# A hybrid pooling, RWKV-7 and mixture-of-experts layer: front reordered, expert loop split and its matmuls reordered

### Which function is being tuned?

```python
def trunk_layer(x, mod, shift_fn, s0_f, s0_b, lp):
    shift1, scale1, gate1, shift2, scale2, gate2 = mod
    hn = rmsnorm(x, lp['norm_mix_w']) * (1.0 + scale1) + shift1
    proj = hn @ lp['w_in']
    merge = jax.nn.sigmoid(proj[..., OFF_MERGE:] + lp['b_merge'])
    y_pool = pool_branch(proj[..., :OFF_R], lp['pool_w'], lp['pool_scale']) @ lp['w_pool_out']
    y_rwkv, sf, sb = rwkv_branch(proj[..., OFF_R:OFF_MERGE], shift_fn, s0_f, s0_b, lp)
    y_rwkv = y_rwkv @ lp['w_rwkv_out']
    mixed = (merge[..., :D_MODEL] * y_pool + merge[..., D_MODEL:] * y_rwkv) @ lp['w_o']
    x = (x + gate1 * mixed).astype(x.dtype)
    hn2 = rmsnorm(x, lp['norm_ffn_w']) * (1.0 + scale2) + shift2
    x = (x + gate2 * moe(hn2, lp)).astype(x.dtype)
    return x, sf, sb

def moe(h, lp):
...
    for e in range(N_EXPERTS):
        gu = xt @ lp['expert_w_gu'][e] + lp['expert_b_gu'][e]
        glu = jnp.minimum(gu[:, :D_FF], SWIGLU_LIMIT)
        lin = jnp.clip(gu[:, D_FF:], -SWIGLU_LIMIT, SWIGLU_LIMIT)
        act = glu * jax.nn.sigmoid(SWIGLU_ALPHA * glu) * (lin + 1.0)
        out = out + combine[:, e:e + 1] * (act @ lp['expert_w_down'][e] + lp['expert_b_down'][e])
```

### Which lines change?

In the front the first two R chunks are requested ahead of the small low-rank weights, and the small loads are spread between later chunks; two P chunks come ahead of the last three B chunks, and the pooling projection runs ahead of `u_mats` (4 accumulations of 8 matmuls, 13.98 us on the timeline). Three matmuls on constants are put between the last rows of modulation A. In the scan's second sequence the starting state enters through zero-padded 128-row matmuls. In the expert loop the gate columns of the last two up units come ahead of the linear columns, the gather of the next expert moves behind the transposes of the activation, its turn behind the down matmuls, and the two pairs of up-bias matmuls (rows 0 to 63 and 64 to 127 of the array, each in two column halves) stand side by side at the end. The loops of TensorE, ScalarE and SyncE run 31 fixed items and then read the item count. Small counts in a PSUM bank move from bank 4 to bank 7 (not shown).

```diff
@@ -78,10 +78,12 @@
                            ("B", 5), ("B", 6), ("R", 1), ("B", 7), ("B", 8), ("R", 4), ("B", 9), ("B", 10), ("R", 5), ("B", 11),
-                           ("B", 12), ("B", 13), ("B", 14), ("B", 15))):
+                           ("B", 12))):
         add(k[0], k[1], n % FRING)
...
         add("P", i, i)
+    for i in range(13, 16):
+        add("B", i, i - 8)
     for i, slot in enumerate((2, 3, 4, 5, 6, 7, 6, 7)):
@@ -315,7 +319,7 @@
     CUM_BANK = (4, 5, 6, 7, 4, 5, 4, 5)
-    U_BANK = ((4, 5), (6, 7), (0, 1), (4, 5))
+    U_BANK = ((4, 5), (6, 7), (4, 5), (6, 7))
     UNITS = [u for r in range(4) for u in (("R", r), ("X", r))] + [("M", m) for m in range(16)]
@@ -362,23 +366,33 @@
         rows(rows_b, 47, r128(A["norm_final_w"]), 8, "rows_b_in")
+        def next_chunk(c):
+            name_, count = freed(c)
+            sp.wait_ge(S(name_), count)
+            chunk(c)
+        next_chunk(AT["R", 6])
         sp.wait_ge(S("consts_ready"), ZEROS)
...
             sp.dma_start(a2[d][d * HS:(d + 1) * HS, :], A["iclr_a2"][0, d]).then_inc(S("lora_in"), 16)
+        next_chunk(AT["R", 7])
+        sp.dma_start(w0row, A["decay_w0"].to_broadcast([P, 2, RW])).then_inc(S("lora_in"), 16)
         sp.dma_start(gw2, A["gate_w2"][0]).then_inc(S("lora_in"), 16)
-        sp.dma_start(w0row, A["decay_w0"].to_broadcast([P, 2, RW])).then_inc(S("lora_in"), 16)
-        sp.dma_start(poolw[:], A["pool_w"][0].rearrange("g c d -> c g d")).then_inc(S("lora_in"), 16)
+        for c in range(AT["R", 7] + 1, AT["R", 3] + 1):
+            next_chunk(c)
         for d, n in enumerate(("state_fwd", "state_bwd")):
...
                              A[n][0, 0, 2 * q:2 * q + 2].rearrange("h v k -> v h k")).then_inc(S("state_in"), 16)
+        for c in range(AT["R", 3] + 1, AT["M", 0]):
+            next_chunk(c)
+        sp.dma_start(poolw[:], A["pool_w"][0].rearrange("g c d -> c g d")).then_inc(S("poolw_in"), 16)
+        for c in range(AT["M", 0], AT["PO", 0]):
+            next_chunk(c)
         sp.dma_start(rtw[:], A["router_w"][0].rearrange("(k p) e -> p k e", p=P)).then_inc(S("router_in"), 16)
         sp.dma_start(rtb[:], A["router_b"].rearrange("o e -> e o")).then_inc(S("router_in"), 16)
-        for c in range(FRING, AT["PO", 0]):
-            name_, count = freed(c)
-            sp.wait_ge(S(name_), count)
-            chunk(c)
@@ -412,14 +426,19 @@
+        def expert(it, e):
+            for u in range(NU):
+                sp.wait_ge(S("chunk_used"), it * NU + (u + 1 - NU))
+                expert_unit(e, u)
+        with sp.Fori(1, NE - 1) as it:
+            expert(it, it)
         sp.wait_ge(S("items_ready"), 1)
         n_items = sp.value_load(item[0:1, ITEMS:ITEMS + 1], min_val=NE, max_val=NE + EXTRA)
-        with sp.Fori(1, n_items) as it:
-            e = sp.value_load(item[0:1, bass.ds(it, 1)], min_val=0, max_val=NE - 1)
-            for u in range(NU):
-                sp.wait_ge(S("chunk_used"), it * NU + (u + 1 - NU))
-                expert_unit(e, u)
+        with sp.Fori(NE - 1, n_items) as it:
+            expert(it, sp.value_load(item[0:1, bass.ds(it, 1)], min_val=0, max_val=NE - 1))
@@ -518,6 +537,12 @@
+        pool.wait_ge(S("x6_mm"), 2)
+        step(g.memset(s0p, 0.0))
+        for h in range(2):
+            r = slice(h * HS, (h + 1) * HS)
+            signal(g.tensor_copy(s0p[r, :, h, :], s0t[r, :, :]), "s0p_ready", h + 1)
         pool.wait_ge(S("y_mm"), 2)
@@ -574,6 +599,10 @@
                 mod_rows("A", MC * g + r, banks[MODA_BANK[g]][:, 0:TT], "moda_mm")
+                if g and r < MC - 1:
+                    if r == 0:
+                        pe.wait_ge(S("consts_ready"), MASKS)
+                    mm(banks[6][:, :], ones[:], mqr[:].rearrange("p d k t -> p (d k t)"), start=True, stop=True)
         for g in range(2):
@@ -703,7 +732,7 @@
             pe.wait_ge(S("scan_ops_ready"), s + 1)
-            name, count = (("cum_used", 8), ("kk_ready", 1), ("raw_copied", RTILES), ("umat_ev", 2))[n]
+            name, count = (("cum_used", 8), ("kk_ready", 1), ("umat_ev", 2), ("umat_ev", 4))[n]
             pe.wait_ge(S(name), count)
@@ -731,17 +760,16 @@
-        def pool_proj():
-            pe.wait_ge(S("umat_ev"), 6)
-            for c in range(2):
-                arrived(pe, AT["P", c])
-                w = ring_in(AT["P", c])
-                for s in range(NS):
-                    for k in range(KT):
-                        last = mm(banks[s][:, 256 * c:256 * c + 256], hnT[:, k, s * T:(s + 1) * T], w[:, k, :],
-                                  start=(k == 0), stop=(k == KT - 1))
-                last.then_inc(S("pu_mm"), 1)
+        def pool_proj(c):
+            pe.wait_ge(S("raw_copied"), RTILES)
+            arrived(pe, AT["P", c])
+            w = ring_in(AT["P", c])
+            for s in range(NS):
+                for k in range(KT):
+                    last = mm(banks[s][:, 256 * c:256 * c + 256], hnT[:, k, s * T:(s + 1) * T], w[:, k, :],
+                              start=(k == 0), stop=(k == KT - 1))
+            last.then_inc(S("pu_mm"), 1)
@@ -817,16 +846,18 @@
         b_turn(2)
-        for s in range(NS):
-            for d in range(2):
-                u_mats(s, d)
+        pool_proj(0)
+        pool_proj(1)
+        u_mats(0, 0)
+        u_mats(0, 1)
         b_rows(13)
+        u_mats(1, 0)
+        u_mats(1, 1)
+        b_rows(14)
         vt_turn()
-        b_rows(14)
         b_rows(15)
...
         rk_mm()
-        pool_proj()
         merge_tile(0)
@@ -931,19 +962,18 @@
                 pe.wait_ge(S("x6_ev"), d + 3)
-            elif d == 0:
-                pe.wait_ge(S("u_ev"), 2)
-                pe.wait_ge(S("y_evac"), 1)
+            else:
+                pe.wait_ge(S("u_ev"), d + 1)
+                pe.wait_ge(S("s0p_ready"), 2)
+                if d == 0:
+                    pe.wait_ge(S("y_evac"), 1)
             for q in range(NT):
+                if s == 1:
+                    mm(banks[d][:, q * P:(q + 1) * P], qr[:, d, s, q, 0, :], s0p[:, d * NT + q, :, :].rearrange("p h v -> p (h v)"),
+                       start=True, stop=False)
                 for h in range(2):
-                    r = slice(h * HS, (h + 1) * HS)
-                    if s == 0:
-                        o = banks[d][:, (2 * q + h) * HS:(2 * q + h + 1) * HS]
-                    else:
-                        o = banks[6 * d + h][:, q * HS:(q + 1) * HS]
-                    last = mm(o, kqm(s, d)[:, h, q, 0, :], vt[:, s, (2 * q + h) * HS:(2 * q + h + 1) * HS], start=True, stop=(s == 0))
-                    if s == 1:
-                        last = mm(o, qr[r, d, s, q, 0, :], s0t[r, d * NT + q, :], start=False, stop=True)
+                    o = slice((2 * q + h) * HS, (2 * q + h + 1) * HS)
+                    last = mm(banks[d][:, o], kqm(s, d)[:, h, q, 0, :], vt[:, s, o], start=(s == 0), stop=(s == 0 or h == 1))
             last.then_inc(S("z_mm"), 1)
@@ -1184,25 +1214,30 @@
         pe.wait_ge(S("sele_ready"), 1)
-        pe.wait_ge(S("items_ready"), 1)
-        n_items = pe.value_load(item[0:1, ITEMS:ITEMS + 1], min_val=NE, max_val=NE + EXTRA)
         up_bias(L, 2)
         up_bias(G, 0)
-        with pe.Fori(0, n_items) as it:
+        def up_part(u, b, o):
+            w = ring[:, 2 * u:2 * u + 2, :]
+            for i in range(2):
+                for h in range(2):
+                    last = mm(b[h * SLOTS:(h + 1) * SLOTS, :], xg[:, 2 * (u % 2) + i, u // 2, :], w[:, i, o + h * 512:o + (h + 1) * 512],
+                              start=False, stop=(u == GU_UNITS - 1 and i == 1))
+            return last
+        def expert(it):
...
                 pe.wait_ge(S(f"slot{2 * u}_full"), it * 16 + 16 * (FRONT_USES[2 * u] + 1))
-                w = ring[:, 2 * u:2 * u + 2, :]
-                for i in range(2):
-                    for b, o in ((G, 0), (L, FF)):
-                        for h in range(2):
-                            last = mm(b[h * SLOTS:(h + 1) * SLOTS, :], xg[:, 2 * (u % 2) + i, u // 2, :], w[:, i, o + h * 512:o + (h + 1) * 512],
-                                      start=False, stop=(u == GU_UNITS - 1 and i == 1))
-                last.then_inc(S("chunk_used"), 1)
-            pe.wait_ge(S("sel_ready"), it + 2)
-            gather()
+                last = up_part(u, G, 0)
+                if u < 2:
+                    up_part(u, L, FF).then_inc(S("chunk_used"), 1)
+            last.then_inc(S("g_mm"), 1)
+            for u in range(2, GU_UNITS):
+                up_part(u, L, FF).then_inc(S("chunk_used"), 1)
             pe.wait_ge(S("pw_ready"), it + 1)
@@ -1218,8 +1253,9 @@
             last.then_inc(S("actT_done"), 1)
-            pe.wait_ge(S("xgt_ready"), it + 2)
-            gather_turn()
+            pe.wait_ge(S("sel_ready"), it + 2)
+            gather()
@@ -1232,8 +1268,9 @@
-            pe.wait_ge(S("sele_ready"), it + 2)
-            up_bias(L, 2)
+            pe.wait_ge(S("xgt_ready"), it + 2)
+            gather_turn()
```

(84 more changed lines are left out.)

### What did one profiled run look like?

The page is one execution under the profiler, slowest core; times in us unless marked ns, Lnnn a source line. Parts: engine busy times, 40 slices in busy tenths (PEclk is TensorE's granted clock), DMA queues, the critical chain, the costliest instruction groups (busy, mean ns, idle before and its releaser), DMA issues.

```text
span 1341.8 us, 17186 instructions
## 1 busy us (share of the span) xinstructions
PE 1286.1 (96%) x6853; PEld 596.2 (44%) x6853; DVE 339.9 (25%) x757; ACT 217.3 (16%) x397; POOL 31.3 (2%) x74
## 2 busy tenths in 40 slices
PE   4899899999999999999999999999999999999997
PEld 2677789977833333333333333333333333333332
DVE  0648963405232111111211111121111111211113
ACT  2232123210131111111111111111111111111112
POOL 3000120001000000000000000000000000000000
PEclk8899999979999999999999999999999999999998
DMA  9958502147549999999999999999999999999990
GB/s 333 333 194 293 179 1 64 57 141 253 228 174 427 425 427 425 424 425 424 424 423 425 426 427 424 424 427 429 428 426 426 424 423 427 424 428 428 425 426 38
DMA packets 65451, 462.42 MB, mean 345 GB/s; under 512 B 7687, under 2 KB 30894, under 8 KB 40846
## 3 DMA queue, kind: packets, MB, share of 16 engines
q1 hardware_dynamic: 63102, 457.67, 83.3%
q0 software_dynamic: 944, 3.03, 0.6%
q10 hardware_dynamic: 1376, 1.31, 0.3%
HBM read 460.66 MB, written 1.33 MB: 344 GB/s over the span
## 4 chain that ended last, share of the span: by engine, by line
PE 91%; DVE 4%; SPq 3%; issue 1%; ACT 0%; DMA 0%; DVEq 0%
PE bank L1200 33%; PE bank L1231 17%; PE bank L1182 5%; PE bank L1242 5%; PE bank L606 4%; PE bank L1146 4%; PE bank L631 3%; PE bank L1214 2%; PE bank L1042 2%; PE bank L1079 2%; DVE pmT L2006 2%; PE bank L1219 2%; PE bank L742 1%; PE bank L944 1%; PE bank L1208 1%; PE bank L562 1%
## 5 line engine op out<-in xcount | busy, mean ns | idle before, releaser
L1200 PE MATMUL bank<-ring,gate 128*64 128x512 f32 x2048 | 446.5, 594 | 0.0
L1200 PEld LDWEIGHTS bank<-ring,gate 128*64 128x64 f32 x2048 | 144.2, 137 | 300.0 <-issue 300.0
L1231 PE MATMUL bank<-ring,pmT 128*64 128x512 f32 x1024 | 226.8, 595 | 12.2 <-DVE pmT L2006 12.2
L1998 DVE TENSOR_SCALAR gate<-bank 128x512 f32<-128x512 f32 x32 | 22.1, 691 | 712.0 <-PE bank L1200 712.0
L1231 PEld LDWEIGHTS bank<-ring,pmT 128*64 128x64 f32 x1024 | 73.1, 137 | 143.8 <-issue 143.8
L1547 ACT ACTIVATE corr<-gate 128x512 f32<-128x512 f32 x32 | 20.1, 630 | 530.2 <-DVE gate L1998 530.2
L1182 PE MATMUL bank<-qr,vt 32*64 32x512 f32 x264 | 69.8, 613 | 0.8 <-issue 0.8
L1242 PE MATMUL bank<-kk 64*128 64x512 f32 x256 | 63.6, 615 | 0.0
L631 PE MATMUL bank<-hnT,ring 128*128 128x256 f32 x240 | 57.6, 397 | 5.2 <-DMA ring<-in_w_in 5.2
L1146 PE MATMUL bank<-bt,vt 128*64 128x512 f32 x264 | 62.3, 592 | 0.0
L606 PE MATMUL bank<-hnT,ring 128*128 128x256 f32 x256 | 55.9, 379 | 0.0
(11 more groups left out here) (351 smaller groups left out, 1008.6 us busy)
## 6 DMA issues: line engine op xcount, KB each, us to landing
ring<-in_expert_w_gu SPq DMA_DIRECT2D x128, 2048.0 KB, 11.1
ring<-in_expert_w_down SPq DMA_DIRECT2D x64, 2048.0 KB, 10.7
ring<-in_w_mod SPq DMA_DIRECT2D x24, 1024.0 KB, 9.7
ring<-in_w_in SPq DMA_DIRECT2D x17, 1024.0 KB, 8.1
ring<-in_w_o SPq DMA_DIRECT2D x4, 1024.0 KB, 9.5
ring<-in_w_pool_out SPq DMA_DIRECT2D x2, 1024.0 KB, 7.0
ring<-in_w_rwkv_out SPq DMA_DIRECT2D x2, 1024.0 KB, 11.8
pr<-gate_rows POOLq DMA_DIRECT2D x4, 512.0 KB, 8.2
```

The lines of the kernel that those rows point to most:

```text
L1200: last = mm(b[h * SLOTS:(h + 1) * SLOTS, :], xg[:, 2 * (u % 2) + i, u // 2, :], w[:, i, o + h * 512:o + (h + 1) * 512], start=False, stop= ...
L1231: last = mm(G[h * SLOTS:(h + 1) * SLOTS, :], actT[:, i, u, :], w[:, i, h * 512:(h + 1) * 512], start=False, stop=(u == DN_UNITS - 1 and i ...
```

### What were the times without the change?

| what | value |
|---|---|
| time of the profiled execution; its span | 1343.58 us; 1341.8 us |
| TensorE busy; VectorE; ScalarE | 96%; 25%; 16% of the span |
| front, up to the first up matmul of expert 0 | 387.2 us |
| one expert, first up matmul to the next one's | 29.53 us |
| data read from HBM | 460.66 MB |

### Did it help?

The kernel now needs 3.3% less time.

The kernel after takes 1298.32 us (median of 4 runs, 1297.34 to 1299.06), 1342.74 us before beside it: a ratio of 0.9672, 95% interval 0.9655 to 0.9688. That is 44.4 us less, where about 28 us were forecast. The profiled executions have spans of 1296.1 and 1341.8 us.

The account below looks back on a forecast made before the run. TensorE was taken to bound both the front and the expert loop. From 1342.8 us, 12 us (front and item count) and 16 us (loop) were subtracted, giving 1314.8 us; predicted 1315 us, range 1307 to 1328.

Parts of the forecast that it names:

- the expert loop: Expert loop: net 0.5 us saved per expert, times 32, about 16 us.
- the item count: Ahead of expert 0: the item count is no longer read there, saving 1 us.
- the front: Front, before the expert loop: w_in wait, slow clock and VectorE wait go, about 11 us, all on the path.
- clock loss at the start: First three projections: about 2.3 us of 13.30 us is slow clock, which constant matmuls in earlier idle time may save.
- a wait for VectorE: Ahead of the last scan matrix: the 3.94 us wait goes, as the pooling projection gives VectorE 14 us to catch up.
- the 5.2 us wait for the first chunk of w_in: First projection: requested ahead of the small loads, the chunk should be there when the norm is, removing 5.21 us.
- Pairing the bias matmuls: Expert loop: the two bias pairs, about 1.0 us each, run side by side and save 1.0 us an expert.
- The two new waits: Expert loop: new waits of about 0.5 us for the activation and about 0.4 us before the scatter.
- the slack of the weights: Expert loop: units land about 15 us ahead of use; eating this keeps most of the gain even at 427 GB/s.
- The forecast's way to the other side: Expert loop: DMA sets the pace, later unit release starves it, 0.3 us longer per expert, 1347 us; slower given 0.03.

### Why the forecast had the direction right and 16 us too little

The forecast was 1315 us (1307 to 1328); the kernel takes 1298.32 us, outside the range, where the kernel before took 1342.74 us. Of the stages that were priced, the expert loop and the item count came out near their sums and the front 3.8 us above; a further stage was left out.

**The main cause of the miss: the scan's second sequence, forecast at nothing, is 13.6 us faster.** The forecast counted only waits and clock loss at the start, a wait for VectorE, the item count and the expert loop. The matmuls of the step in which the starting state is added in this sequence were in the diff, and TensorE was fully busy there, so no row of waits pointed at them. Their cost was inside the busy time: before, 128-row and 64-row matmuls took turns, 0.37 us for each pair of records, and after 5.1 of their 16.2 us the granted clock fell to its lower level (1.2 GHz; 0.50 in the profile, a mean of 0.78 over the whole stretch of 39 us). With the old matmuls put back into the changed kernel it takes 1311.47 us, 13.2 us more, and the clock falls again. With the same 64 records, the same banks and the same operands, ordered by row shape, it takes 1299.37 us, and the clock stays at 1.00. So it is the alternation of row shapes that costs, about 10 us directly and with the clock it brought down, and some 3 us more in the slow block behind. At full clock alone the sixteen pairs of matmuls would be 16 x 0.73 = 11.7 us against 5.4 us, so about 6 of the 13.6 us are the alternation and about 7 the clock that went with it. Part of the 6 us is the change of shape itself (a 128-row record takes 0.18 us in turns and 0.12 us among its like), and part may be that 64-row matmuls on different halves of the rows no longer stood side by side (0.18 against 0.065 us a record); no run separates the two. "TensorEngine Tiling (Array Packing)" of the Trainium skill, Key Properties, states that changing the tiling mode drains TensorE; the times of the 128-row records fit that.

**Front: about 11 us forecast, 14.8 us measured up to the scan; the mis-sized term is how much earlier the first projection starts.** The forecast took only the 5.2 us wait for the first chunk of w_in, and the projection started 8.2 us earlier (34.17 in place of 42.33 us). That the chunk would be there in time held: with the small loads first again the wait is back at 5.76 us and the kernel takes 1306.88 us, 8.6 us more. Nearly all of the other 3 us is that modulation itself ended 2.7 us earlier. Its last matmul block before was

```profile
31.00 1.94 PE L562 MATMUL bank<-ring,cpad 128*32 128x256 f32 x16 [3.27 <-DMA ring<-in_w_mod]
```

and after it starts at 29.13 us and takes 1.07 us. So 0.9 us is that it runs at full clock; without the constant matmuls it takes 1.93 us again. With the small loads first again it starts at 29.94 us, so their order explains 0.8 us; the last 1.1 us are open. The slow clock in the first three projections was rightly read (about 2.3 us forecast, 13.30 to 10.60 us measured), but the constant matmuls are not what removed it there: without them the kernel takes 3.8 us more, while these projections still run in 10.52 us. With the constants in place and the wait ahead of the projections back they took 12.37 us, so it was the wait that made them slow. The earlier place of the pooling projection gave 3.9 us where 3.94 were forecast, and that agreement is partly luck. The 3.94 us wait for VectorE shrank to 0.68 us and a new one of 0.47 us came, 2.8 us less in sum; the rest is that the matmuls behind the old wait no longer run at a lower clock (16 records in 1.81 us before, 1.08 after). This part stands on the two traces, and no run isolates it.

**Item count: 1 us forecast, 0.9 measured.**

**Loop: 16 us forecast, 16.4 measured, and the agreement is luck: the terms were off in both directions.** Pairing the bias matmuls saves 1.0 us an expert as forecast: both pairs take 1.02 us together, and with the pairs apart the kernel takes 1313.41 us. The two new waits were forecast at 0.5 and 0.4 us and came out at 0.2 and about 0.26, so an expert takes 28.68 us, 0.85 less than before and not 0.5 less. That would have given 27 us over 32 experts. It did not, because of a limit that the forecast named and then judged nearly harmless: the slack of the weights, the time by which a unit lands ahead of its use. After 16 experts TensorE had used it up, and from there on each expert takes 29.37 us, the pace at which 12.6 MB arrive (428 GB/s). With half of one unit's bytes left out all periods are 28.68 us and the kernel takes 1286.68 us, so the weights' pace costs 11.6 us. The slack that was eaten is 16 experts times 0.69 us = 11 us; the forecast had 15. The early gate columns need the fourth unit 8 x 0.217 = 1.7 us earlier in each expert, which is part of the difference; the other 2 us are open. "DMA: Bandwidth & Descriptors" of the Trainium skill, Where 436 GB/s comes from, puts the ceiling of the 16 ports at 435.2 GB/s. This trace stays just under it, at 428. The same section of the Trainium skill has about 358 GB/s as the limit of reads from HBM; this trace, with one core at work, is above that, and the measurement decides.

**The forecast's way to the other side, 1347 us,** was that the DMA engines already set the pace and that the later release of the third up unit would starve them. It did not come: TensorE waited for weights only after it had gained its lead, and no expert took longer than before (29.4 against 29.53 us).

### What carries over to other kernels?

Read a busy TensorE by the time of one record, not by its share: where a small matmul takes 0.18 us and its like elsewhere 0.065 to 0.12, look for shapes that take turns, and group them or pad them to one shape. Grouping was as fast as padding here (1299.37 against 1298.32 us), but its sums did not come out as the reference's, and the padded form's did. Two sets of small matmuls on different rows can cost as much as one if they stand side by side: the two bias pairs took 1.02 us together and 1.0 us each apart. When TensorE gets faster beside a stream of weights, count how long the lead lasts before the stream sets the pace; here 16 of 32 experts.

### What did the runs show of the hardware that was not expected?

- The granted clock fell in a stretch where TensorE showed 39 us of 39 us busy; it fell after 5.1 us in which records of two row shapes took turns. Ordered by shape, the same 64 records kept the full clock.
- A DMA share of 1.01 stood beside a kernel that never waited for weights (before), beside one that waited for them in each expert (after, second half), and one of 0.96 to 0.97 beside one at 397 to 402 GB/s with time to spare (half of one unit's bytes left out). Time from issue to landing told more: a median of 11.1 us before, 20.1 after.
- Without the three matmuls on constants, 1.1 us each in the gaps between weight chunks, the changed kernel takes 3.8 us more. In the profiled execution 2.3 us of that lie in slow matmuls right ahead of the projections, and 1.7 us appear 70 us later, in a single slow projection; the cause of that one stays open.
